# First modulation of a decoder step in pairs of 256-column groups, with x and the first weight chunks loaded first

## Chip, cores and metric

One core of one Trainium2 chip. The metric is device time of the whole program in microseconds (us), median of several executions. In the profile PE is the matrix engine, PEld its weight load, ACT, DVE and POOL are the scalar, vector and GpSimd engines, and SPq is the queue that issues the loads.

## Reference

Two layers, six sub-layers (FFN, mixer, FFN, twice), for 512 prompt tokens and 8 single-token samples. Each sub-layer is modulated by shift, scale and gate from a conditioning vector (9 in all: prompt and samples). Cut to the first sub-layer:

```python
mods = (silu(c) @ w_ada[l] + b_ada[l]).reshape(B, 1, 9, D_MODEL)      # D_MODEL = 1024
sh, sc, g = mods[:, :, 0], mods[:, :, 1], mods[:, :, 2]
f = _swiglu(x * (1.0 + sc) + sh, w_ffn_in[l, 0], w_ffn_out[l, 0])      # D_FF = 2816
x = _layernorm(DEEPNORM_ALPHA * x + 0.5 * g * f, ln_g[l, 0], ln_b[l, 0])
```

## The kernel before

Activations lie as 8 tiles of 128 features by 520 tokens, in two halves of 260. Every float32 product is made of three passes over parts (w_hi·h_hi, w_hi·h_lo, w_lo·h_hi). Weights come in chunks of 128 output columns; ACT cuts w_hi and POOL w_lo from the loaded `raw`, in two buffers. The first modulation is made ahead of everything: six groups of 512 columns of `w_ada` (two of shift, two of scale, two of gate), with the 9 conditioning columns as weights, copied to rows and transposed back. Shift and scale are both whole before tile 0 of the first FFN is modulated; the gate's two groups are interleaved with the first two chunks (`first_products`), whose second chunk lags four tiles. The later modulations (line 799) run 256 columns wide, four feature tiles at a time in four column groups of PE, and the four partial sums are added when they are turned.

Of the kernel before, what the change touches and what calls it, by code (L numbers as in the profile page):

```python
# [22 lines left out]
KT = D // 128  # L23
# [28 lines left out]
AFTER = GROUPS - GATE_GROUP  # L52

# [12 lines left out]
def mod_steps_before(n):  # L66

    return 4 + 7 * (n - 1) if n else 0
# [88 lines left out]
def build_step(nc, a, out, last=NSUB):  # L157
# [10 lines left out]
    with ctx:  # L168
# [38 lines left out]
        ada_rows = put("ada_rows", [9, 4, 512], F32, R_TMP)  # L207
# [4 lines left out]
        ada_first = put("ada_first", [128, 4, KT, 512], F32, R_HID + 4 * KT * NTOK)  # L212
        ada_fifth = put("ada_fifth", [128, KT, 512], F32, R_ADA)
# [243 lines left out]
        def first_ada(g):  # L457

            return ada_fifth[:, :, :] if g == 4 else ada_first[:, g % 5]
# [12 lines left out]
        def modulate_samples(pool, n):  # L472

            m = n % 3
            pool.wait_ge(mod_steps, mod_steps_before(n) + (5 if n else 2))
            if n == 0:
                pool.wait_ge(x_copied, KT + 1)
            for t in range(KT):
                if n:
                    pool.wait_ge(normed, KT * (n - 1) + t + 1)  # L480
                pool.tensor_tensor(two(samp_t[:, t]), x[:, t, :, HP:HT], two(mod[:, m, KT + t, 1:9]), ALU.mult  # L481
                                   ).then_inc(samp_mod, 1)
                pool.wait_ge(samp_mod, KT * n + t + 1)
                pool.tensor_tensor(h32[:, t, :, HP:HT], two(samp_t[:, t]), two(mod[:, m, t, 1:9]), ALU.add
                                   ).then_inc(h32_samp, 1)
                if n and t == 0:
                    centre_tile(pool, KT - 1, 1)
# [3 lines left out]
        def _(sp):  # L491
# [16 lines left out]
            def piece(n, q):  # L508

                if q < NADA:  # L510
                    sp.wait_ge(chunk_used, chunks_before(n, True))
                else:
                    sp.wait_ge(ada_used, MT + 2 * groups_before(n) + q - NADA + 1)
                half, (m, g) = q % 2 * (KT // 2), ada_order(n)[q // 2]
                sp.dma_start(ada_w[:, q % NADA, :, :], ada_view(m)[:, half:half + KT // 2, g * ADA_W:(g + 1) * ADA_W]
                             ).then_inc(ada_full[q // 2 % (NADA // 2)], 16)
# [81 lines left out]
            sp.dma_start(res[:, :], a["t_res"]).then_inc(consts_in, 16)  # L598
# [10 lines left out]
            def first(g):  # L609
                sp.dma_start(first_ada(g), ada_view(0)[:, :, g * 512:(g + 1) * 512]).then_inc(first_full[g], 16)  # L610

            for g in range(2):
                first(g)
            sp.dma_start(x_rows[:, :, :], a["x_prompt"][0].rearrange("(j p) n -> p j n", p=128)).then_inc(x_rows_in, 16)
            sp.dma_start(s_rows[:, :], a["x_sample"][:, 0, :]).then_inc(x_rows_in, 16)
            for g in range(2, 4):
                first(g)
            for k in range(2):
                chunk(k, k, ffn_in[0][:, :, k * DFF:k * DFF + 128], KT)
            first(4)  # L620
            sp.wait_ge(rows_made, 1)
            first(5)
            for n in range(last):
                if n in FFN:
# [3 lines left out]
                    with sp.Fori(1, FT) as i:  # L628
                        body(i)

                    if n == 0:
                        sp.wait_ge(rows_made, 6)
# [61 lines left out]
        def _(pool):  # L694
            def even_pool():

                pool.wait_ge(chunk_used, chunks_before(EVEN) + 28)
# [69 lines left out]
        def _(pe):  # L767
# [13 lines left out]
            def turn_group(n, i):  # L781

                pe.wait_ge(rows_copied, 6 + groups_before(n) + i + 1)
# [36 lines left out]
            def first_products(n, q0, q1):  # L820
# [4 lines left out]
                for u in range(KT + LAG):  # L825
                    for k, t, q in ((0, u, q0), (1, u - LAG, q1)):
# [11 lines left out]
                        if n == 0 and k == 0:  # L838

                            first_rows(4 + t // 4, range(t % 4 * 2, t % 4 * 2 + 2))  # L840


            pe.wait_ge(consts_in, 16)
            pe.wait_ge(rows_in, 16 * 8)
            pe.matmul(ps[:, 4, 256:512], ident, res[:, 0:256], start=True, stop=True)
            for k, r in ((0, 128), (1, 112), (2, 96), (3, 128)):
                mm = pe.transpose(ps[:, 0, k * 128:k * 128 + r], p_rows[0:r, k, :], ident[0:r, 0:r])
            mm.then_inc(params_t, 1)
            def first_rows(g, tiles):


                pe.wait_ge(first_full[g], 16)
                for t in tiles:
                    mm = pe.matmul(ps[0:9, (0, 1, 0, 1, 4, 5)[g], :], c_act[:, t, 0:9], first_ada(g)[:, t, :],
                                   start=t == 0, stop=t == KT - 1)
                if t == KT - 1:
                    mm.then_inc(rows_made, 1)

            def first_turned(g):

                pe.wait_ge(rows_copied, g + 1)
                for q in range(4 * g, 4 * g + 4):
                    pe.transpose(ps[:, 6 if g < 4 else 7, q * 9:q * 9 + 9],
                                 ada_rows[:, g % 4, (q % 4) * 128:(q % 4) * 128 + 128], ident[0:9, 0:9]).then_inc(ada_used, 1)

            pe.wait_ge(cond_ready, 1)
            first_rows(0, range(KT))
            first_rows(1, range(KT))
            first_turned(0)
            first_turned(1)  # L870

# [10 lines left out]
            first_rows(2, range(KT))  # L882
            first_rows(3, range(KT))
            first_turned(2)
            first_turned(3)

# [32 lines left out]
            def even_pe():  # L919
                c0 = chunks_before(EVEN)  # L920

                def body(i):
                    for k in range(2):
                        pe.wait_ge(ev("copied"), 2 * (i * 2 + k - 1))
                        product(c0 + i * 2 + k, k, k, KT, h_hi, h_lo)
                first_products(EVEN, 0, 1)
# [272 lines left out]
            for n in range(last):  # L1199
                if n in FFN:  # L1200
                    f0 = FT * ffns_before(n)

                    def body(i):
                        for j in range(2):
                            for k in range(2):
# [5 lines left out]
                                product(chunks_before(n) + i * 4 + 2 * j + k, k, 2 * j + k, KT, h_hi, h_lo)  # L1211
                    first_products(n, 0, 1)
                    if n == 0:
                        first_turned(4)
                        first_turned(5)
                    pe.wait_ge(mod_steps, mod_steps_before(n + 1))
# [65 lines left out]
        def _(act):  # L1282
# [23 lines left out]
            def group_sums(n, i):  # L1306

                act.wait_ge(ada_used, MT + 2 * groups_before(n) + 2 * i + 2)
# [17 lines left out]
            def modulate_act(n):  # L1326

                m = n % 3
                act.wait_ge(mod_steps, mod_steps_before(n) + (5 if n else 2))
                if n:  # L1330
                    act.wait_ge(ada_used, MT + 2 * groups_before(n))
                for t in range(KT):
                    if n:
                        act.wait_ge(normed, KT * (n - 1) + t + 1)
                    act.activation(h32[:, t, :, 0:HP], x[:, t, :, 0:HP], ACT.Identity, scale=mod[:, m, KT + t, 0:1],
# [223 lines left out]
            act.wait_ge(c_ready, 1)  # L1559
            act.wait_ge(c_blank, 1)  # L1560
            act.activation(c_act[:, :, 0:9], c_t[:, :, :], ACT.Silu).then_inc(cond_ready, 1)

            def copy_rows(g):
                act.wait_ge(rows_made, g + 1)
                act.activation(ada_rows[:, g % 4, :], ps[0:9, (0, 1, 0, 1, 4, 5)[g], :], ACT.Identity).then_inc(rows_copied, 1)

            copy_rows(0)
            copy_rows(1)
# [7 lines left out]
            copy_rows(2)  # L1576
# [3 lines left out]
            copy_rows(3)  # L1580
            modulate_act(0)
            copy_rows(4)
            copy_rows(5)
            act.wait_ge(ada_used, MT)
            for n in range(last):
# [3 lines left out]
                if n in FFN:  # L1589
                    f0 = FT * ffns_before(n)  # L1590

                    def body(i, final):
                        for j in range(2):
# [8 lines left out]
                            act.activation(hid_hi[:, bass.ds(i * 2 + j, 1)].rearrange("p a h c -> p (a h) c"), gated[:, j], ACT.Identity).then_inc(hid_hi_done, 1)  # L1602
                    body(0, False)
# [21 lines left out]
        def _(dve):  # L1625
            def modulation(n):

                m, s0 = n % 3, mod_steps_before(n)
                if n:
                    dve.wait_ge(ada_turned, turned_before(n, 0))  # L1630
                else:
                    dve.wait_ge(ada_used, 2 * KT)
# [5 lines left out]
                if n:  # L1638

                    g, b = (params[:, v + (n - 1) * KT:v + n * KT].unsqueeze(2).to_broadcast([128, KT, 9]) for v in (LN_G, LN_B))  # L1640
                    dve.tensor_tensor(mod_b[:, :, :], scale_m, b, ALU.mult).then_inc(mod_steps, 1)
                    dve.wait_ge(mod_steps, s0 + 3)
                    dve.tensor_tensor(scale_m, scale_m, g, ALU.mult).then_inc(mod_steps, 1)
                    dve.tensor_tensor(shift_m, shift_m, mod_b[:, :, :], ALU.add).then_inc(mod_steps, 1)

            def add_bias(n, q0, q1):
                bias = params[:, n * MT + q0:n * MT + q1].unsqueeze(2).to_broadcast([128, q1 - q0, 9])
                bank, at = turned_at(n, q0 * 128 // ADA_W) if n else (6 if q0 < 2 * KT else 7, 9 * q0)
# [3 lines left out]
            def gate(n):  # L1652
# [3 lines left out]
                else:  # L1656
                    dve.wait_ge(ada_used, MT)
# [5 lines left out]
            def modulate(n):  # L1663

                for t in range(KT):
                    if n:
                        normalise_tile(n - 1, t)
                    if t:
                        low(n, t - 1)
                low(n, KT - 1)  # L1670
# [106 lines left out]
            def even_dve():  # L1777

                dve.wait_ge(ev("fg_cut"), 1)
# [246 lines left out]
            modulation(0)  # L2026
            modulate(0)
            gate(0)
            for n in range(last):
                if n in FFN:  # L2030
                    f0 = FT * ffns_before(n)

                    def body(i):
                        for j in range(2):
                            dve.wait_ge(chunk_used, chunks_before(n) + i * 4 + 2 * j + 2)
                            dve.wait_ge(silu_done, f0 + i * 2 + j + 1)
                            if not (n == 0 and is_first(i)):
# [6 lines left out]
                                              ALU.subtract).then_inc(hid_lo_done, 1)  # L2044
                    loop(dve, n == 0, FT // 2, body)
# [41 lines left out]
```

## Time and profile before

| | |
|---|---|
| median of 3 executions | 2506.71 us (2506.61 to 2509.46) |
| profiled execution, its own time | 2509.35 us |
| span of the profile | 2507.3 us |
| mean granted PE clock | 0.961 of full |
| busy PE / PEld / DVE / ACT / POOL | 2368.5 / 2149.5 / 849.2 / 731.2 / 910.8 us |
| share of the chain that ended last, PE | 60% |

The chain starts at the last instruction and goes back to what released it. Busy times of a pipelined PE have modelled ends. The profiled execution is one run; the median is what counts.

### The profile page before, as it was taken

To read this page: it belongs to the slowest core of one execution; us is meant where nothing else is said; L and a number is where in the kernel's file an instruction comes from. 1 tells how busy PE (TensorE), PEld (TensorE's weight loads), DVE (VectorE), ACT (ScalarE), POOL (GpSimd) and SP (SyncE) were. 2 spreads that over 40 slices of the span, in tenths; PEclk is the share of its full clock that TensorE was granted. 3 is DMA by queue.
4 is the path that set the end of the run, shared out by engine and by line. 5 is a ranking of instruction groups with operands and counts; after the bars stand their busy time and mean duration, and the time that the engine had idled before them with its cause. 6 is when DMAs were issued, how large, how long until landed. Compare 5 with 4: busy or idle time off the path is not lost.

```text
span 2507.3 us, 44451 instructions
## 1 busy us (share of the span) xinstructions
PE 2368.5 (94%) x18470; PEld 2149.5 (86%) x18470; DVE 849.2 (34%) x1014; ACT 731.2 (29%) x1067; POOL 910.8 (36%) x473
## 2 busy tenths in 40 slices
PE   7999999989988998899999999999999997999996
PEld 2799988869974348799999899998879997999996
DVE  1122212336634556422223422221344354222233
ACT  3222222253221332522222342221233224222223
POOL 1244432334330004444443544443344434444443
PEclk9999999989985998899999999999999998999998
DMA  7232366636732432233365223337652322332331
GB/s 286 59 92 88 89 214 204 195 91 178 207 98 86 140 107 70 65 92 92 89 193 171 69 84 92 92 94 240 194 162 77 92 86 60 92 92 88 102 93 46
DMA packets 448317, 298.41 MB, mean 119 GB/s; under 512 B 20102, under 2 KB 422118, under 8 KB 448086
## 3 DMA queue, kind: packets, MB, share of 16 engines
q1 hardware_dynamic: 448214, 296.92, 39.0%
q8 instruction: 78, 1.28, 0.2%
q14 instruction: 25, 0.20, 0.0%
HBM read 291.36 MB, written 5.53 MB: 118 GB/s over the span
## 4 chain that ended last, share of the span: by engine, by line
PE 60%; DVE 5%; POOL 2%; ACT 2%; issue 2%; DMA 0%; DVEq 0%; SPq 0%; ACTq 0%; POOLq 0%
PE ps L776 51%; POOL x L468 1%; PE ps L799 1%; PE ps L1114 1%; DVE sq L1713 1%; PE ps L1068 1%; PE ps L1064 1%; POOL samp_t L481 0%; DVE x L1693 0%; PE ps L1121 0%; PE ps L1089 0%; PE ps L789 0%; DVE h_lo L1679 0%; DVE probs L1896 0%; PE ps L834 0%
## 5 line engine op out<-in xcount | busy, mean ns | idle before, releaser
L718 POOL TENSOR_TENSOR w_lo<-raw,w_hi 128x1024 fp32r<-128x1024 f32 (+1 forms) x303 | 792.3, 2616 | 1270.4 <-ACT w_hi L1346 1270.4
L776 PE MATMUL ps<-h_hi,w_hi 128*128 128x260 f32 x3584 | 725.8, 284 | 18.8 <-POOL w_lo L718 9.5
L776 PE MATMUL ps<-h_hi,w_lo 128*128 128x260 f32 x3584 | 725.0, 284 | 0.0
L776 PE MATMUL ps<-h_lo,w_hi 128*128 128x260 f32 x3584 | 724.3, 284 | 0.0
L1346 ACT ACTIVATE w_hi<-raw 128x1024 fp32r<-128x1024 f32 (+1 forms) x303 | 341.4, 1127 | 1164.5 <-PE ps L776 1082.7
L776 PEld LDWEIGHTS ps<-h_hi,w_hi 128*128 128x128 f32 x3584 | 555.3, 189 | 23.5 <-DVE h_lo L1972 9.6
L776 PEld LDWEIGHTS ps<-h_hi,w_lo 128*128 128x128 f32 x3584 | 555.7, 189 | 0.0
L776 PEld LDWEIGHTS ps<-h_lo,w_hi 128*128 128x128 f32 x3584 | 554.3, 189 | 0.0
L776 PE MATMUL ps<-hid_hi,w_hi 128*128 128x260 f32 x1408 | 294.3, 290 | 0.0
L2039 DVE TENSOR_TENSOR gated<-silu_a,ps 128x520 f32<-128x520 f32 x88 | 61.3, 697 | 657.8 <-PE ps L776 642.4
L776 PE MATMUL ps<-hid_hi,w_lo 128*128 128x260 f32 x1408 | 284.0, 283 | 0.0
L776 PE MATMUL ps<-hid_lo,w_hi 128*128 128x260 f32 x1408 | 283.0, 282 | 0.0
L776 PEld LDWEIGHTS ps<-hid_hi,w_hi 128*128 128x128 f32 x1408 | 216.5, 189 | 39.0 <-issue 38.9
L2042 DVE TENSOR_TENSOR hid_lo<-gated,hid_hi 128x520 f32 (+1 forms) x88 | 207.9, 2362 | 82.5 <-ACT hid_hi L1602 82.5
L776 PEld LDWEIGHTS ps<-hid_lo,w_hi 128*128 128x128 f32 x1408 | 217.5, 189 | 0.0
L776 PEld LDWEIGHTS ps<-hid_hi,w_lo 128*128 128x128 f32 x1408 | 217.1, 189 | 0.0
L1688 DVE SCALAR_TENSOR_TENSOR x<-ps,mod,x 128x512 f32<-128x512 f32 x48 | 36.0, 750 | 444.9 <-PE ps L776 444.8
L1713 DVE TENSOR_TENSOR sq<-x,shift 128x520 f32<-128x520 f32 x48 | 98.1, 2053 | 0.8
L799 PE MATMUL ps<-ada_w,c_act 128*32 128x256 f32 x960 | 73.4, 390 | 4.0 <-DMA ada_w<-w_ada 4.0
L468 POOL TENSOR_TENSOR x<-x,mean 128x520 f32<-128x520 f32 x42 | 55.5, 1351 | 58.2 <-ACT mean L1291 58.2
L740 POOL TENSOR_TENSOR proj<-proj 128x520 f32<-128x520 f32 x4 | 5.1, 1290 | 188.8 <-ACT hn_sq L1468 188.8
L834 PE MATMUL ps<-h_hi,w_hi 128*128 128x260 f32 x112 | 31.4, 368 | 39.5 <-DVE h_lo L1679 38.0
(295 smaller groups left out, 1867.0 us busy)
## 6 DMA issues: line engine op xcount, KB each, us to landing
raw<-w_ffn_in SPq DMA_DIRECT2D x173, 512.0 KB, 3.6
ada_w<-w_ada SPq DMA_DIRECT2D x120, 512.0 KB, 6.3
raw<-w_ffn_out SPq DMA_DIRECT2D x64, 704.0 KB, 4.6
pages<-cache_k SPq DMA_DIRECT2D x64, 256.0 KB, 2.9
pages<-cache_v SPq DMA_DIRECT2D x64, 256.0 KB, 2.9
raw<-w_in_even SPq DMA_DIRECT2D x27, 512.0 KB, 4.5
raw<-w_in_odd SPq DMA_DIRECT2D x23, 512.0 KB, 3.6
ada_first<-w_ada SPq DMA_DIRECT2D x5, 2048.0 KB, 14.2
```

The source lines that it names most:

```text
L468: eng.tensor_tensor(x[:, t], x[:, t], mean[:, :, :], ALU.subtract).then_inc(centred[part], 1)
L718: pool.tensor_tensor(w_lo[:, k, 0:kt, :], raw[:, k, 0:kt, :], w_hi[:, k, 0:kt, :].bitcast(F32), ALU.subtract).then_inc(chunk_cut, chunks)
L776: mm = pe.matmul(ps[:, 2 * q + half, 0:HT], w[:, k, t, :], v[:, kt0 + t, half, :], start=start and t == 0 and step == 0, stop=stop and t = ...
L799: mm = pe.matmul(ps[32 * t:32 * t + 32, bank, 0:ADA_W], c_act[:, at, :], ada_w[:, q % NADA, t, :], start=at < KT // 2, stop=at >= KT // 2)
L834: mm = pe.matmul(ps[:, 2 * q + half, 0:HT], w[:, t, :], v[:, t, half, :], start=t == 0 and step == 0, stop=t == KT - 1 and step == 2)
L1064: pe.matmul(ps[:, u % 2, 0:(j + 1) * 128], proj[r, QF + m, j * 128:(j + 1) * 128], proj[r, KF + m, 0:(j + 1) * 128], start=True, stop=True ...
L1068: pe.matmul(ps[:, u % 2, 0:SEQ - k * 128], proj[r, KR + m, k * 128:(k + 1) * 128], proj[r, QR + m, k * 128:SEQ], start=True, stop=True).th ...
L1346: act.activation(w_hi[:, k, 0:kt, :], raw[:, k, 0:kt, :], ACT.Identity).then_inc(hi_cut, chunks)
L1688: dve.scalar_tensor_tensor(xt[:, :, 0:HP], ps[:, 2 * q:2 * q + 2, 0:HP], g[:, 0:1], xt[:, :, 0:HP], ALU.mult, ALU.add).then_inc(drained, 1)
L1713: dve.tensor_tensor(sq[:, t % 2], x[:, t], shift[:, :, :], ALU.subtract).then_inc(shifted, 1)
L2039: dve.tensor_tensor(gated[:, j], silu_a[:, j], pair(2 * j + 1), ALU.mult).then_inc(gate_done, 1)
L2042: dve.tensor_tensor(hid_lo[:, m].rearrange("p a h c -> p (a h) c"), gated[:, j], hid_hi[:, m].rearrange("p a h c -> p (a h) c").bitcast(F3 ...
```

## The change

The first modulation is made in twelve groups of 256 columns in column groups, like the later ones. Shift and scale groups alternate, so that pair p gives both for tiles 2p and 2p+1, which are modulated as soon as they are there; pairs 1 to 3 are summed inside the first products, whose lag goes from four tiles to three. The four gate groups are loaded behind chunks 2 and 3, and summed inside chunk 2. The order of loads becomes: the needed parts of the constants, x, chunks 0 and 1, parameters, the eight groups of shift and scale, chunks 2 and 3, gate, the rest of the constants. The core of the diff:

```diff
+FIRST_LAG = 3
 def mod_steps_before(n):
-    return 4 + 7 * (n - 1) if n else 0
+    return 7 * n
...
+        first_sums = put("first_sums", [128, GATE_GROUP, ADA_W], F32, R_TMP)
+        gate_sums = put("gate_sums", [128, 2, ADA_W], F32, R_TMP + 16 * NTOK)
...
+        def first_columns(i):
+            g = i % 2 * (GATE_GROUP // 2) + i // 2 if i < GATE_GROUP else i
+            return ada_view(0)[:, :, g * ADA_W:(g + 1) * ADA_W]
+        def first_bank(i):
+            return 5 - i % 2 if i < GATE_GROUP else 7
...
-            pool.wait_ge(mod_steps, mod_steps_before(n) + (5 if n else 2))
             for t in range(KT):
+                pool.wait_ge(mod_steps, mod_steps_before(n) + (5 if n else 2 + t // 2))
...
-            sp.dma_start(res[:, :], a["t_res"]).then_inc(consts_in, 16)
+            for lo, hi in ((0, 384), (1637, 1710)):
+                sp.dma_start(res[:, lo:hi], a["t_res"][:, lo:hi]).then_inc(consts_in, 16)
+            sp.dma_start(x_rows[:, :, :], a["x_prompt"][0].rearrange("(j p) n -> p j n", p=128)).then_inc(x_rows_in, 16)
+            sp.dma_start(s_rows[:, :], a["x_sample"][:, 0, :]).then_inc(x_rows_in, 16)
+            for k in range(2):
+                chunk(k, k, ffn_in[0][:, :, k * DFF:k * DFF + 128], KT)
             # ... parameters ...
+            def first(i):
+                sp.dma_start(first_ada(i), first_columns(i)).then_inc(first_full[i // 2], 16)
+            for i in range(GATE_GROUP):
+                first(i)
...
+                    if n == 0:
+                        body(1)
+                        sp.wait_ge(rows_made, 2)
+                        for i in range(GATE_GROUP, GROUPS):
+                            first(i)
+                        sp.dma_start(res[:, 384:1637], a["t_res"][:, 384:1637]).then_inc(x_rows_in, 16)
...
                 # PE, first_products
+                lag = LAG if n else FIRST_LAG
+                for u in range(KT + lag):
+                    if n == 0 and u in (0, 2, 4):
+                        first_rows(u + 2)
+                        first_rows(u + 3)
...
-                        if n == 0 and k == 0:
-                            first_rows(4 + t // 4, range(t % 4 * 2, t % 4 * 2 + 2))
+                    if n == 0 and u in (0, 2, 4):
+                        first_turned(u + 2)
+                        first_turned(u + 3)
+            def first_rows(i):
+                if i % 2 == 0:
+                    pe.wait_ge(first_full[i // 2], 32)
+                for t in range(KT):
+                    r = 32 * (t % 4)
+                    mm = pe.matmul(ps[r:r + 32, first_bank(i), 0:ADA_W], c_act[:, t, :], first_ada(i)[:, t, :],
+                                   start=t < KT // 2, stop=t >= KT // 2)
+                mm.then_inc(rows_made, 1)
+            def first_turned(i):
+                pe.wait_ge(rows_copied, i + 1)
+                if i in (4, 6):
+                    pe.wait_ge(mod_steps, i // 2)
+                bank, at = first_turned_at(i)
+                for u in range(2):
+                    mm = pe.matmul(ps[:, bank, at + u * 9:at + u * 9 + 9], first_kept(i)[:, u * 128:(u + 1) * 128], four_parts,
+                                   start=True, stop=True)
+                mm.then_inc(ada_used, 1)
+            def first_gates(t):
+                i = GATE_GROUP + t - 1
+                if GATE_GROUP < i <= GROUPS:
+                    first_turned(i - 1)
+                if GATE_GROUP <= i < GROUPS:
+                    first_rows(i)
...
                 # DVE
+            def first_modulation(p):
+                dve.wait_ge(ada_used, 2 * p + 2)
+                dve.wait_ge(mod_steps, 1)
+                bias = params[:, 0:MT].rearrange("p (s q) -> p s q", s=3)[:, 0:2, 2 * p:2 * p + 2]
+                dve.tensor_tensor(mod[:, 0].rearrange("p (s q) c -> p s q c", s=3)[:, 0:2, 2 * p:2 * p + 2],
+                                  ps[:, 6 + p % 2, 0:36].rearrange("p (s q c) -> p s q c", s=2, q=2),
+                                  bias.unsqueeze(3).to_broadcast([128, 2, 2, 9]), ALU.add).then_inc(mod_steps, 1)
```

On ACT, the rows of a pair are copied just ahead of the modulation of its tiles, and the gate's rows behind the first `hid_hi`. PE makes the x transposes first, then the first pair, and waits for the gate ahead of chunk 3.

## Rows read from the trace of the kernel before

**Rows 1.** PE by stretch: stretch, length, busy (instructions), granted clock, DMA share, GB/s.

```profile
13.26:28.80 15.54, 15.54 (x33) 1.00 1.04 388
...
35.51:49.41 13.90, 13.90 (x35) 1.00 1.01 367
...
53.55:90.00 36.45, 32.78 (x152) 0.93 0.04 13
```

**Rows 2.** Costliest groups of the page: the later modulations' column-grouped sums.

```profile
L799 PE MATMUL ps<-ada_w,c_act 128*32 128x256 f32 x960 | 73.4, 390 | 4.0 <-DMA ada_w<-w_ada 4.0
```

**Rows 3.** Timeline around chunk 2: start, duration, engine, line, operation.

```profile
83.63 1.06 ACT L1346 ACTIVATE w_hi<-raw 128x1024 fp32r<-128x1024 f32 x1 [3.80 <-PE ps L863]
...
84.76 5.16 POOL L718 TENSOR_TENSOR w_lo<-raw,w_hi 128x1024 fp32r<-128x1024 f32 x2 [28.63 <-ACT w_hi L1346]
...
87.26 0.48 PE L776 MATMUL ps<-h_hi,w_hi 128*128 128x260 f32 x2 [3.67 <-POOL w_lo L718]
...
94.79 1.06 ACT L1346 ACTIVATE w_hi<-raw 128x1024 fp32r<-128x1024 f32 x1 [8.15 <-PE ps L776]
```

More of the change, by code:

```diff
@@ L206, in build_step @@
         early_lo = put("early_lo", [128, KT, 128], F32R, R_ADA + 8192)
-        ada_rows = put("ada_rows", [9, 4, 512], F32, R_TMP)
+        first_sums = put("first_sums", [128, GATE_GROUP, ADA_W], F32, R_TMP)
+        gate_sums = put("gate_sums", [128, 2, ADA_W], F32, R_TMP + 16 * NTOK)
         x_rows = put("x_rows", [128, 4, D], F32, R_H)
@@ L211, in build_step @@
         s_rows = put("s_rows", [NS, D], F32, R_H + 16384 + 2048)
-        ada_first = put("ada_first", [128, 4, KT, 512], F32, R_HID + 4 * KT * NTOK)
-        ada_fifth = put("ada_fifth", [128, KT, 512], F32, R_ADA)
+        ada_first = put("ada_first", [128, GATE_GROUP, KT, ADA_W], F32, R_HID + 4 * KT * NTOK)
+        ada_gate = put("ada_gate", [128, 2, KT, ADA_W], F32, R_ADA)
         h32 = put("h32", [128, KT, 2, HT], F32, R_HID)
@@ L455, in ada_view, with first_ada, first_turned_at, first_kept @@
             return w_view(a["w_ada"][n // 3])[:, :, (n % 3) * MT * 128:(n % 3 + count) * MT * 128]
-        def first_ada(g):
-            return ada_fifth[:, :, :] if g == 4 else ada_first[:, g % 5]
+        def first_columns(i):
+            g = i % 2 * (GATE_GROUP // 2) + i // 2 if i < GATE_GROUP else i
+            return ada_view(0)[:, :, g * ADA_W:(g + 1) * ADA_W]
+        def first_ada(i):
+            return ada_gate[:, i - GATE_GROUP] if i in (GATE_GROUP, GATE_GROUP + 1) else ada_first[:, i % (GATE_GROUP + 2)]
+        def first_bank(i):
+            return 5 - i % 2 if i < GATE_GROUP else 7
+        def first_turned_at(i):
+            return (6 + i // 2 % 2, i % 2 * 18) if i < GATE_GROUP else (6, 36 + (i - GATE_GROUP) * 18)
+        def first_kept(i):
+            return first_sums[:, i] if i < GATE_GROUP else gate_sums[:, i % 2]
         def centre(eng, n, part):
@@ L512, in piece @@
                 else:
-                    sp.wait_ge(ada_used, MT + 2 * groups_before(n) + q - NADA + 1)
+                    sp.wait_ge(ada_used, GROUPS + 2 * groups_before(n) + q - NADA + 1)
                 half, (m, g) = q % 2 * (KT // 2), ada_order(n)[q // 2]
@@ L608, in _ @@
                 sp.dma_start(p_rows[r:r + src.shape[0], k, :], src).then_inc(rows_in, 16)
[L609 to L622, printed above, removed]
+            def first(i):
+                sp.dma_start(first_ada(i), first_columns(i)).then_inc(first_full[i // 2], 16)
+            for i in range(GATE_GROUP):
+                first(i)
             for n in range(last):
@@ L627, in body @@
                             chunk(chunks_before(n) + i * 2 + k, k, ffn_in[n][:, :, bass.ds(i * 128 + k * DFF, 128)], KT)
-                    with sp.Fori(1, FT) as i:
+                    if n == 0:
[4 more added lines that the diff above has]
+                        sp.dma_start(res[:, 384:1637], a["t_res"][:, 384:1637]).then_inc(x_rows_in, 16)
+                    with sp.Fori(1 if n else 2, FT) as i:
                         body(i)
                     if n == 0:
-                        sp.wait_ge(rows_made, 6)
+                        sp.wait_ge(rows_made, GROUPS)
                     q, total = 0, 2 * GROUPS * len(ADAS[n])
@@ L695, in even_pool @@
             def even_pool():
+                pool.wait_ge(x_rows_in, 48)
                 pool.wait_ge(chunk_used, chunks_before(EVEN) + 28)
@@ L781, in turn_group @@
             def turn_group(n, i):
-                pe.wait_ge(rows_copied, 6 + groups_before(n) + i + 1)
+                pe.wait_ge(rows_copied, GROUPS + groups_before(n) + i + 1)
                 m, g = ada_order(n)[i]
@@ L824, in first_products @@
                 second_hi, second_lo = (early_hi, early_lo) if n else (w_hi[:, 1], w_lo[:, 1])
-                for u in range(KT + LAG):
-                    for k, t, q in ((0, u, q0), (1, u - LAG, q1)):
+                lag = LAG if n else FIRST_LAG
[3 more added lines that the diff above has]
+                        first_rows(u + 3)
+                    for k, t, q in ((0, u, q0), (1, u - lag, q1)):
                         if not 0 <= t < KT:
@@ L837, in first_products @@
                             mm.then_inc(chunk_used, 1)
-                        if n == 0 and k == 0:
-                            first_rows(4 + t // 4, range(t % 4 * 2, t % 4 * 2 + 2))
-            pe.wait_ge(consts_in, 16)
-            pe.wait_ge(rows_in, 16 * 8)
-            pe.matmul(ps[:, 4, 256:512], ident, res[:, 0:256], start=True, stop=True)
-            for k, r in ((0, 128), (1, 112), (2, 96), (3, 128)):
-                mm = pe.transpose(ps[:, 0, k * 128:k * 128 + r], p_rows[0:r, k, :], ident[0:r, 0:r])
@@ L848, in _ @@
[L848 to L870, printed above, removed]
+                    if n == 0 and u in (0, 2, 4):
[9 more added lines that the diff above has]
+                mm.then_inc(rows_made, 1)
@@ L872, in _ @@
+            pe.wait_ge(consts_in, 32)
+            pe.matmul(ps[:, 4, 256:512], ident, res[:, 0:256], start=True, stop=True)
             pe.wait_ge(x_rows_in, 32)
@@ L881, in _ @@
             mm.then_inc(x_t, 1)
[L882 to L885, printed above, removed]
+            pe.wait_ge(rows_in, 16 * 8)
+            for k, r in ((0, 128), (1, 112), (2, 96), (3, 128)):
+                mm = pe.transpose(ps[:, 0, k * 128:k * 128 + r], p_rows[0:r, k, :], ident[0:r, 0:r])
+            mm.then_inc(params_t, 1)
+            pe.wait_ge(cond_ready, 1)
+            pe.wait_ge(x_copied, KT + 1)
+            first_rows(0)
+            first_rows(1)
+            first_turned(0)
+            first_turned(1)
             def shift_sums(n):
@@ L925, in body @@
                         product(c0 + i * 2 + k, k, k, KT, h_hi, h_lo)
+                pe.wait_ge(x_rows_in, 48)
                 first_products(EVEN, 0, 1)
@@ L1210, in body @@
                                     pe.wait_ge(gate_done if k else silu_done, f0 + i * 2 + j - 1)
-                                product(chunks_before(n) + i * 4 + 2 * j + k, k, 2 * j + k, KT, h_hi, h_lo)
+                                gates = n == 0 and is_first(i) and k == 0
+                                if n == 0 and is_first(i) and k == 1:
+                                    pe.wait_ge(mod_steps, mod_steps_before(1))
+                                product(chunks_before(n) + i * 4 + 2 * j + k, k, 2 * j + k, KT, h_hi, h_lo,
+                                        between=first_gates if gates else None)
                     first_products(n, 0, 1)
[L1213 to L1216, printed above, removed]
+                    if n:
+                        pe.wait_ge(mod_steps, mod_steps_before(n + 1))
                     loop(pe, True, FT // 2, body)
@@ L1306, in group_sums @@
             def group_sums(n, i):
-                act.wait_ge(ada_used, MT + 2 * groups_before(n) + 2 * i + 2)
+                act.wait_ge(ada_used, GROUPS + 2 * groups_before(n) + 2 * i + 2)
                 act.activation(ada_sums[:, i % 2, :], ps[:, group_bank(n, i), 0:ADA_W], ACT.Identity).then_inc(rows_copied, 1)
@@ L1328, in modulate_act @@
                 m = n % 3
-                act.wait_ge(mod_steps, mod_steps_before(n) + (5 if n else 2))
                 if n:
-                    act.wait_ge(ada_used, MT + 2 * groups_before(n))
+                    act.wait_ge(mod_steps, mod_steps_before(n) + 5)
+                    act.wait_ge(ada_used, GROUPS + 2 * groups_before(n))
                 for t in range(KT):
@@ L1334, in modulate_act @@
                         act.wait_ge(normed, KT * (n - 1) + t + 1)
+                    elif t % 2 == 0:
+                        copy_rows(t)
+                        copy_rows(t + 1)
+                        act.wait_ge(mod_steps, 2 + t // 2)
                     act.activation(h32[:, t, :, 0:HP], x[:, t, :, 0:HP], ACT.Identity, scale=mod[:, m, KT + t, 0:1],
@@ L1557, in second_product, with copy_rows @@
                     body(i)
[L1559 to L1568, printed above, removed]
+            def copy_rows(i):
+                act.wait_ge(rows_made, i + 1)
+                if i >= GATE_GROUP + 2:
+                    act.wait_ge(ada_used, i - 1)
+                act.activation(first_kept(i), ps[:, first_bank(i), 0:ADA_W], ACT.Identity).then_inc(rows_copied, 1)
+            act.wait_ge(eps_ready, 1)
+            act.activation(root_try[:, :], eps_ln[:, :], ACT.Silu)
             for t in range(KT):
@@ L1575, in _ @@
                            ACT.Identity).then_inc(x_copied, 1)
-            copy_rows(2)
+            act.wait_ge(c_ready, 1)
+            act.wait_ge(c_blank, 1)
+            act.activation(c_act[:, :, 0:9], c_t[:, :, :], ACT.Silu).then_inc(cond_ready, 1)
             act.wait_ge(x_copied, KT + 1)
@@ L1579, in _ @@
                 cut(0, k, k, KT)
-            copy_rows(3)
             modulate_act(0)
-            copy_rows(4)
-            copy_rows(5)
-            act.wait_ge(ada_used, MT)
+            act.wait_ge(ada_used, GATE_GROUP)
             for n in range(last):
@@ L1602, in body @@
                             act.activation(hid_hi[:, bass.ds(i * 2 + j, 1)].rearrange("p a h c -> p (a h) c"), gated[:, j], ACT.Identity).then_inc(hid_hi_done, 1)
+                            if n == 0 and is_first(i) and j == 0:
+                                for g in range(GATE_GROUP, GROUPS):
+                                    copy_rows(g)
                     body(0, False)
@@ L1628, in modulation @@
                 m, s0 = n % 3, mod_steps_before(n)
[L1629 to L1632, printed above, removed]
+                dve.wait_ge(ada_turned, turned_before(n, 0))
                 add_bias(n, 0, 2 * KT)
@@ L1637, in modulation @@
                 dve.wait_ge(mod_steps, s0 + 2)
[L1638 to L1644, printed above, removed]
+                g, b = (params[:, v + (n - 1) * KT:v + n * KT].unsqueeze(2).to_broadcast([128, KT, 9]) for v in (LN_G, LN_B))
+                dve.tensor_tensor(mod_b[:, :, :], scale_m, b, ALU.mult).then_inc(mod_steps, 1)
+                dve.wait_ge(mod_steps, s0 + 3)
+                dve.tensor_tensor(scale_m, scale_m, g, ALU.mult).then_inc(mod_steps, 1)
+                dve.tensor_tensor(shift_m, shift_m, mod_b[:, :, :], ALU.add).then_inc(mod_steps, 1)
+            def first_modulation(p):
[5 more added lines that the diff above has]
+                                  bias.unsqueeze(3).to_broadcast([128, 2, 2, 9]), ALU.add).then_inc(mod_steps, 1)
             def add_bias(n, q0, q1):
                 bias = params[:, n * MT + q0:n * MT + q1].unsqueeze(2).to_broadcast([128, q1 - q0, 9])
-                bank, at = turned_at(n, q0 * 128 // ADA_W) if n else (6 if q0 < 2 * KT else 7, 9 * q0)
+                bank, at = turned_at(n, q0 * 128 // ADA_W) if n else first_turned_at(GATE_GROUP)
                 dve.tensor_tensor(mod[:, n % 3, q0:q1], ps[:, bank, at:at + 9 * (q1 - q0)].rearrange("p (q c) -> p q c", c=9),
@@ L1656, in gate @@
                 else:
-                    dve.wait_ge(ada_used, MT)
+                    dve.wait_ge(ada_used, GROUPS)
                 add_bias(n, 2 * KT, MT)
@@ L1669, in modulate @@
                         low(n, t - 1)
+                    if n == 0 and t % 2 == 0:
+                        first_modulation(t // 2)
                 low(n, KT - 1)
@@ L1777, in even_dve @@
             def even_dve():
+                dve.wait_ge(x_rows_in, 48)
                 dve.wait_ge(ev("fg_cut"), 1)
@@ L2025, in _ @@
             dve.tensor_copy(c_t[:, :, :], params[:, C_AT:C_AT + 72].rearrange("p (b t) -> p t b", b=9)).then_inc(c_ready, 1)
-            modulation(0)
+            scale_bias = params[:, KT:2 * KT]
+            dve.tensor_scalar(scale_bias, scale_bias, 1.0, None, ALU.add).then_inc(mod_steps, 1)
             modulate(0)
-            gate(0)
             for n in range(last):
@@ L2044, in body @@
                                               ALU.subtract).then_inc(hid_lo_done, 1)
+                            if n == 0 and is_first(i) and j == 0:
+                                gate(0)
                     loop(dve, n == 0, FT // 2, body)
```

## Prediction

> PE is the bound almost everywhere (94% busy), but at the start the engine does dear work that the change makes cheap. The six first-modulation groups of 512 columns cost 15.54 us for the first pair and 13.90 us for the second [rows 1], and the last two stretch the first product over most of 53.55 to 90.00 us, a further 13.9 us by the price of the second pair. That is 43.3 us of PE time. The later modulations already use column groups: 60 groups of 256 columns took 73.4 us busy [rows 2], 1.22 us each, so twelve cost 14.7 us. PE saves about 28.6 us.
>
> The start then becomes bound by loads. At the 388 GB/s of 13.26 to 28.80 us [rows 1], constants, x, two chunks and the parameters (3.65 MB) are in by about 12 us, the four pairs of shift and scale (2.1 MB each) at 17.4, 22.9, 28.3 and 33.7 us. Behind the last pair stand its sums (2.4 us), tile 4 of the first product (1.4), the turn and bias (0.7), then scaling and cutting of tile 6 (2.5), tiles 6 and 7 (2.8) and three lagging tiles (2.0): about 45.5 us. The third chunk's cut takes 1.06 us on ACT and half of 5.16 us on POOL [rows 3] and is partly hidden, so PE starts it near 47 us instead of 87.26 us [rows 3]. Inside it the four gate groups add 4.9 us and the turns 1.2; by 47.4 us they are loaded. With 5.7 us of product and 1.5 us for a lower clock (it was 0.93 in 53.55 to 90.00 [rows 1]), it ends near 60.3 us. Before, ACT's cut that waits for its end began at 94.79 us [rows 3]. This gives 34.5 us; all behind it should shift unchanged, as its loads and cuts keep their distance.
>
> It ends on the other side most likely if the column groups here do not overlap and PE, idle between pairs, holds the low clock: 41 us of sums at half speed and the waits for loads would eat the gain, for about 2513 us.
>
> I predict 2472 us, range 2463 to 2485; chances 0.96 faster by over 0.2%, 0.03 within 0.2%, 0.01 slower by over 0.2%.

## The result and the profile after

The changed kernel takes 2476.93 us (median of 4, 2474.07 to 2479.31) against 2506.66 us (median of 4, 2503.64 to 2509.46) for the kernel before: 29.7 us less, ratio 0.9881 with the 95% interval 0.9864 to 0.9898. The profiled execution took 2477.3 us, its span is 2475.5 us, the mean granted clock 0.961.

First the busy times of the page after, then its group of the later modulations' sums, which answers to [rows 2]:

```profile
PE 2340.4 (95%) x18590; PEld 2150.9 (87%) x18590; DVE 850.8 (34%) x1017; ACT 734.0 (30%) x1074; POOL 903.7 (37%) x473
...
L821 PE MATMUL ps<-ada_w,c_act 128*32 128x256 f32 x960 | 73.2, 389 | 3.1 <-DMA ada_w<-w_ada 3.1
```

PE is busy 28.1 us less than before; the later sums cost what they did (73.4 us before). Where the time of the start went is read from the timeline after: start, duration, engine, line, operation. These are the sums of the four pairs, the start of the third chunk (which answers to 87.26 us in [rows 3]) and ACT's cut behind its end (94.79 us in [rows 3]):

```profile
21.98 3.64 PE L874 MATMUL ps<-ada_first,c_act 128*32 128x256 f32 x32 [3.66 <-DMA ada_first<-w_ada]
...
28.01 1.93 PE L874 MATMUL ps<-ada_first,c_act 128*32 128x256 f32 x32 [1.13 <-DMA ada_first<-w_ada]
...
35.32 2.68 PE L874 MATMUL ps<-ada_first,c_act 128*32 128x256 f32 x32 [2.84 <-DMA ada_first<-w_ada]
...
42.00 1.93 PE L874 MATMUL ps<-ada_first,c_act 128*32 128x256 f32 x32
...
54.99 0.51 PE L798 MATMUL ps<-h_hi,w_hi 128*128 128x260 f32 x2 [0.79 <-POOL w_lo L740]
...
67.31 1.06 ACT L1386 ACTIVATE w_hi<-raw 128x1024 fp32r<-128x1024 f32 x1 [3.11 <-PE ps L798]
```

Below, "the third chunk is done", or the mark, means the start of this cut of ACT. It comes 27.5 us earlier than before. Behind it both kernels run the same 18160 matmuls. Before and after, PE by stretch: stretch, length, busy (instructions), granted clock, DMA share, GB/s. The kernel before:

```profile
94.79:2507.30 2412.51, 2293.08 (x18160) 0.96 0.39 116
```

The changed kernel:

```profile
0.00:17.70 17.70, 8.55 (x42) 1.00 0.79 258
17.70:42.00 24.30, 16.67 (x156) 0.79 1.11 349
42.00:54.99 12.99, 11.19 (x108) 1.00 1.05 353
54.99:67.31 12.32, 12.32 (x130) 1.00 0.37 114
...
67.31:2475.50 2408.19, 2291.67 (x18160) 0.96 0.38 116
```

The part behind the third chunk differs by 4.3 us between these two executions, with the same work in it. In the experiments below it ranged from 2403.3 to 2412.2 us, with no order by what was changed; a few microseconds of any one time are of that kind. The mark of the third chunk is therefore the sharper reading, the median time the one that counts. The mark has a limit too: it is read from one profiled execution of each kernel, so how far it moves from execution to execution is not measured.

PE's waits in the first 80 us after show that loads now hold the start. The columns are what was waited for, us in total, times, longest:

```profile
PE ps L874 <- DMA ada_first<-w_ada: 7.6, 3, 3.7
PE ps L904 <- DMA s_rows<-x_sample: 5.6, 1, 5.6
PE ps L898 <- DMA res<-t_res: 3.4, 1, 3.4
PE ps L860 <- DVE h_lo L1726: 1.0, 1, 1.0
PE ps L798 <- POOL w_lo L740: 0.8, 1, 0.8
```

### The profile page after: what moved, and what is told of

It is laid out like the page before. It is cut to its first block, busy times and chain, and to the rows that moved or that the text cites. A ratio compares the mean times of both kernels' runs of the same rounds, so it can differ in the third digit from the quotient of the medians.

```text
span 2475.5 us, 44744 instructions
## 1 busy us (share of the span) xinstructions
PE 2340.4 (95%) x18590; PEld 2150.9 (87%) x18590; DVE 850.8 (34%) x1017; ACT 734.0 (30%) x1074; POOL 903.7 (37%) x473
## 4 chain that ended last, share of the span: by engine, by line
PE 61%; DVE 5%; POOL 2%; ACT 2%; issue 2%; DMA 0%; DVEq 0%; POOLq 0%; SPq 0%; ACTq 0%
PE ps L798 52%; POOL x L487 1%; PE ps L821 1%; PE ps L1148 1%; DVE sq L1760 1%; PE ps L1102 1%; PE ps L1098 1%; PE ps L860 0%; DVE x L1740 0%; PE ps L1155 0%; PE ps L1123 0%; POOL samp_t L500 0%; PE ps L811 0%; DVE probs L1944 0%; DVE h_lo L1726 0%
## 6 DMA issues: line engine op xcount, KB each, us to landing
ada_first<-w_ada SPq DMA_DIRECT2D x10, 1024.0 KB, 11.8
```

## Experiments

The question was which part of the change pays: the column groups, or the order (x first, pairs, gate in the third chunk). Two kernels make each alone, two ask why the loads came later than forecast, two split the order.

### Column groups alone

The kernel before, its order kept:

```diff
-                    mm = pe.matmul(ps[0:9, (0, 1, 0, 1, 4, 5)[g], :], c_act[:, t, 0:9], first_ada(g)[:, t, :],
-                                   start=t == 0, stop=t == KT - 1)
+                    r = 32 * (t % 4)
+                    mm = pe.matmul(ps[r:r + 32, (0, 1, 0, 1, 4, 5)[g], :], c_act[:, t, :], first_ada(g)[:, t, :],
+                                   start=t < KT // 2, stop=t >= KT // 2)
```

and turned with `four_parts`, a matrix that adds the four partial sums as they are transposed.

> The kernel before with one thing of the change: its six 512-column groups are summed in column groups (four feature tiles side by side, partial sums added when turned). Loads, their order, whole shift and scale ahead of tile 0, and the gate inside the first two chunks stay as before. Theory A (cheap sums are the main gain; once they are cheap the loads bound the start in either order): PE loses about 29 us of its 43.3 us of sums, the third chunk starts near 59 us instead of 87.26 us, and the kernel takes about 2479 us, within 4 us of the changed kernel. Theory B (the order is the main gain: x first, tiles modulated by pairs, gate later): with the old order the loads of all of shift and scale and the modulation behind them hold the start, so the cheap sums alone bring under 12 us, about 2495 us or more.

Measured: 2494.4 us, ratio to before 0.9951 (0.9931 to 0.9972), about 12 us less. The third chunk is done at 82.61 us, 12.2 us earlier. So theory A missed: the cheap sums alone do not bring it. Theory B's figure, 2495 us, is near, and its reason is looked at below. First the line of before at which shift and scale are whole:

```profile
50.54 0.31 DVE L1649 TENSOR_TENSOR mod<-ps,params 128x144 f32<-128x144 f32 x1 [40.52 <-PE ps L863]
```

The timeline of this kernel:

```profile
18.82 1.92 PE L855 MATMUL ps<-ada_first,c_act 128*32 128x512 f32 x16 [1.69 <-DMA ada_first<-w_ada]
...
36.37 2.46 PE L855 MATMUL ps<-ada_first,c_act 128*32 128x512 f32 x16 [3.33 <-DMA ada_first<-w_ada]
...
42.75 0.31 DVE L1650 TENSOR_TENSOR mod<-ps,params 128x144 f32<-128x144 f32 x1 [32.62 <-PE ps L864]
...
46.11 0.77 PE L834 MATMUL ps<-h_hi,w_hi 128*128 128x260 f32 x2 [3.40 <-DVE h_lo L1680]
...
71.28 1.06 ACT L1347 ACTIVATE w_hi<-raw 128x1024 fp32r<-128x1024 f32 x1 [4.84 <-PE ps L864]
...
74.91 0.77 PE L776 MATMUL ps<-h_hi,w_hi 128*128 128x260 f32 x2 [3.67 <-POOL w_lo L718]
...
82.61 1.06 ACT L1347 ACTIVATE w_hi<-raw 128x1024 fp32r<-128x1024 f32 x1 [8.31 <-PE ps L776]
```

A 512-column group here takes 1.92 us at the full clock, against 6.95 us (half of 13.90 us) before, but PE waits for loads, 9.5 us in three waits. Shift and scale are whole at 42.75 us, no product may start before, and the cut of the third chunk waits for the gate's turn at 71.28 us, with PE idle for 3.67 us behind it. The third chunk's product then runs at a granted clock of 0.76, as it did before (0.77).

### The order alone

The changed kernel with its groups summed in nine columns, one feature tile after the other:

```diff
-                    r = 32 * (t % 4)
-                    mm = pe.matmul(ps[r:r + 32, first_bank(i), 0:ADA_W], c_act[:, t, :], first_ada(i)[:, t, :],
-                                   start=t < KT // 2, stop=t >= KT // 2)
+                    mm = pe.matmul(ps[0:9, first_bank(i), 0:ADA_W], c_act[:, t, 0:9], first_ada(i)[:, t, :],
+                                   start=t == 0, stop=t == KT - 1)
```

> The changed kernel with its twelve 256-column groups summed in nine columns of PE over all eight feature tiles, one tile after the other, and turned from nine rows; order of loads, pairs and place of the gate stay as changed. By the rows of before a group of 256 columns then costs about 3.5 us instead of 1.0. Theory A: the eight groups of shift and scale add 19 us less what hides in 7.6 us of waits for loads, the gate groups add 9.5 us: third chunk starts near 67 us instead of 54.99 us, about 2498 us. Theory B: the pairs hide most of it under loads: at most 8 us slower than the changed kernel, 2485 us or less.

Measured: 2504.5 us, ratio to before 0.9987 (0.9973 to 1.0), about 3 us less than before, with an interval from nothing to 7 us; the third chunk is done at 94.22 us, 0.6 us earlier. Theory B missed by far: without cheap sums the order brings next to nothing, and theory A's 2498 us was too low as well. Its sums:

```profile
22.00 9.17 PE L873 MATMUL ps<-ada_first,c_act 128*9 128x256 f32 x32 [3.55 <-DMA ada_first<-w_ada]
...
32.18 7.07 PE L873 MATMUL ps<-ada_first,c_act 128*9 128x256 f32 x32
...
42.02 7.08 PE L873 MATMUL ps<-ada_first,c_act 128*9 128x256 f32 x32
...
52.56 7.08 PE L873 MATMUL ps<-ada_first,c_act 128*9 128x256 f32 x32
...
94.22 1.06 ACT L1385 ACTIVATE w_hi<-raw 128x1024 fp32r<-128x1024 f32 x1 [3.42 <-PE ps L798]
```

From the second pair on PE waits for no load: the 7.07 us of a pair exceed the 6 us in which one loads, so the engine is the bound again. The two halves are not additive: 12.2 us and 0.6 us each by itself, 27.5 us together.

### Parameters ahead of x

The eight parameter loads moved ahead of x and the two chunks:

```diff
+            for k, r, src in parts:
+                sp.dma_start(p_rows[r:r + src.shape[0], k, :], src).then_inc(rows_in, 16)
             sp.dma_start(x_rows[:, :, :], a["x_prompt"][0].rearrange("(j p) n -> p j n", p=128)).then_inc(x_rows_in, 16)
...
-            for k, r, src in parts:
-                sp.dma_start(p_rows[r:r + src.shape[0], k, :], src).then_inc(rows_in, 16)
```

> The changed kernel with the eight small parameter loads issued ahead of x and the first two chunks instead of behind them. In the changed kernel the DMA moved 236 GB/s from 10.26 to 17.70 us, where these loads were issued, against 366 GB/s before it. Theory A (late loads of shift and scale made the gain smaller than forecast, part of it from this gap): the gap closes, the first pair's sums start about 2.5 us earlier than 21.98 us and all later pairs with them, so that the third chunk starts 2 to 3 us earlier than 54.99 us, about 2474.5 us. Rival (clock and PE work set the pairs, not the loads): third chunk within 1 us of 54.99 us, no change of the time.

Measured: 2481.86 us (4 runs, 2474.30 to 2483.65), ratio to before 0.9897 (0.9878 to 0.9915), the third chunk done at 67.21 us, against 67.31 us. The gap did not close, it moved: its stretches are

```profile
0.00:10.00 10.00, 1.22 (x2) 1.00 0.49 139
10.00:17.70 7.70, 3.58 (x16) 1.00 1.07 371
17.70:41.91 24.21, 20.02 (x180) 0.86 1.10 350
```

The first 10 us move 139 GB/s instead of 272, x comes later (its transposes start at 14.12 us instead of 10.26 us), and the last pair's sums start at 41.91 us, against 42.00 us in the changed kernel:

```profile
41.91 1.93 PE L874 MATMUL ps<-ada_first,c_act 128*32 128x256 f32 x32 [0.68 <-DMA ada_first<-w_ada]
```

The small loads cost about as much in either place; by an estimate from the rates, 236 instead of 366 GB/s over 7.44 us is a loss of some 2.6 us, and 139 instead of 272 GB/s over 10 us one of some 3.6 us. Theory A's remedy failed. The median is 4.9 us above that of the changed kernel, but the two intervals against before overlap and the marks are 0.1 us apart, so no loss is shown either.

### Rows of 2 KB

Each load of the first modulation takes four feature tiles by 512 columns (the sums then use wrong weights, so only its times are of use):

```diff
-                sp.dma_start(first_ada(i), first_columns(i)).then_inc(first_full[i // 2], 16)
+                sp.dma_start(first_flat(i), ada_view(0)[:, i % 2 * 4:i % 2 * 4 + 4, i // 2 * 512:i // 2 * 512 + 512]).then_inc(first_full[i // 2], 16)
```

> The changed kernel with each of the twelve loads of the first modulation taken as four feature tiles by 512 columns instead of eight by 256: the same bytes in pieces of 2 KB instead of 1 KB, so the weights of the first modulation are not the right ones; nothing else changes. Theory A (part of the late loads is the rate: 348 GB/s here, 388 GB/s with the 2 KB rows of before): rate back at 380 to 390 GB/s, pairs 5.4 us apart instead of 6.0, third chunk 2 to 3 us earlier, about 2474.5 us. Rival (the rate is set by something else, such as what PE, ACT and POOL do meanwhile): rate stays at 348 GB/s and the third chunk starts within 1 us of 54.99 us.

Measured: 2476.7 us, ratio to before 0.987 (0.9852 to 0.9888). The stretch up to the last pair's sums and the cut behind the third chunk:

```profile
17.70:39.48 21.78, 16.99 (x157) 0.76 1.06 384
```

```profile
64.79 1.06 ACT L1389 ACTIVATE w_hi<-raw 128x1024 fp32r<-128x1024 f32 x1 [3.11 <-PE ps L801]
```

The rate rises from 349 to 384 GB/s and the third chunk is done 2.5 us earlier, as theory A said. The median time did not fall with it: its part behind the third chunk took 2412.2 us in the profiled execution, 2408.2 us after the change. The mark shows the cost of the short rows; a gain in time from longer ones is not shown.

### Pairs undone

The changed kernel, but all of shift and scale summed and given its bias ahead of tile 0 and of the first product:

```diff
             first_turned(1)
+            for i in range(2, GATE_GROUP, 2):
+                first_rows(i)
+                first_rows(i + 1)
+                first_turned(i)
+                first_turned(i + 1)
...
-                    if n == 0 and u in (0, 2, 4):
-                        first_rows(u + 2)
-                        first_rows(u + 3)
...
-                dve.wait_ge(ada_used, 2 * p + 2)
+                dve.wait_ge(ada_used, GATE_GROUP)
```

> The changed kernel without its pairs: same loads in the same order, same column groups, same place of the gate, but all eight groups of shift and scale are summed, turned and given their bias before tile 0 is modulated and before the first product starts. Done so far: the column groups alone take 12.2 us off the time at which the third chunk is done (94.79 to 82.61 us), the order alone 0.6 us, both together 27.5 us. Theory C (the missing 15 us come from several parts of the order, the pairs are the smaller one: only 3.6 us of products ran before the last pair's sums at 42.00 us): first product at about 47 us, paced by ACT and PE at 1.4 us a tile, third chunk done at about 72 us instead of 67.31 us, so the kernel takes 4 to 6 us more than the changed one, about 2482 us. Theory D (modulating by pairs under the loads is where the 15 us come from): third chunk done near 80 us, about 2490 us or more.

Measured: 2486.13 us, ratio to before 0.9925 (0.9908 to 0.9941), the third chunk done at 73.78 us, 6.5 us later than with the pairs:

```profile
41.32 1.93 PE L868 MATMUL ps<-ada_first,c_act 128*32 128x256 f32 x32 [0.91 <-DMA ada_first<-w_ada]
...
47.00 0.77 PE L857 MATMUL ps<-h_hi,w_hi 128*128 128x260 f32 x2 [2.63 <-DVE h_lo L1724]
...
73.78 1.06 ACT L1384 ACTIVATE w_hi<-raw 128x1024 fp32r<-128x1024 f32 x1 [3.11 <-PE ps L798]
```

That is near theory C's 72 us; theory D's 80 us is not reached. The median is 9.2 us above that of the changed kernel, where theory C had 4 to 6 us. Of this the mark explains 6.5 us; the rest is within the few microseconds by which the part behind it varies.

### Old order, column groups, gate in the third chunk

```diff
-                        if n == 0 and k == 0:
-                            first_rows(4 + t // 4, range(t % 4 * 2, t % 4 * 2 + 2))
...
+            def first_gates(t):
+                if t in (1, 2):
+                    first_rows(4, range(4 * t - 4, 4 * t))
+                if t == 3:
+                    first_turned(4)
+                if t in (3, 4):
+                    first_rows(5, range(4 * t - 12, 4 * t - 8))
+                if t == 5:
+                    first_turned(5)
```

with the copies on ACT behind the first `hid_hi`, the gate's bias behind the first `hid_lo` (the two parts of the first FFN's hidden values), and PE's wait for it ahead of the fourth chunk.

> The kernel before with its six groups of 512 columns in column groups, and its two gate groups moved from the first two chunks into the third, ahead of the wait that now stands before the fourth; loads, their order and whole shift and scale stay as before. Theory C (the gate's place matters once the sums are cheap): 8.8 us of sums and 1.85 us of turns leave the first two chunks, the cut of the third chunk no longer waits for them (it cost PE 3.67 us), and some 6.5 us come back inside the third chunk: that chunk is done near 75.5 us instead of 82.61 us, about 2487 us. Theory D (the place of the gate only moves the same work, the pairs bring the rest): third chunk done at 81 us or later, about 2493 us.

Measured: 2485.24 us, ratio to before 0.9922 (0.9905 to 0.9938). The modulation starts at 41.45 us, the third chunk without a wait, and it is done at 72.59 us:

```profile
41.45 0.31 DVE L1664 TENSOR_TENSOR mod<-ps,params 128x144 f32<-128x144 f32 x1 [31.27 <-PE ps L873]
...
56.34 1.06 ACT L1358 ACTIVATE w_hi<-raw 128x1024 fp32r<-128x1024 f32 x1 [2.20 <-PE ps L835]
...
59.92 0.51 PE L777 MATMUL ps<-h_hi,w_hi 128*128 128x260 f32 x2
...
72.59 1.06 ACT L1358 ACTIVATE w_hi<-raw 128x1024 fp32r<-128x1024 f32 x1 [3.43 <-PE ps L777]
```

Theory C, and more than it expected: 10.0 us between the two marks (82.61 and 72.59 us). Not all of it is the gate's place: 1.3 us were there at 41.45 us already, where the two kernels still do the same work and the other one had run its last 512-column group at a lower clock (2.46 us instead of 1.92 us). From here to the changed kernel 5.3 us are left for pairs, narrower groups, load order and the shorter lag together.

The stretches behind the modulation show one more thing in these 5.3 us:

```profile
41.45:45.00 3.55, 0.00 (x0) 0.50 1.05 408
45.00:50.00 5.00, 4.54 (x20) 0.50 1.09 368
50.00:55.00 5.00, 5.00 (x39) 0.88 0.13 39
```

PE waits 4.05 us for the first tile and then starts the first product at the low clock, while the changed kernel ran at a granted clock of 1.00 from 42.00 to 67.31 us. The first 13 records of the product take 5.84 us, where 13 later ones take 3.1 us: by this estimate more than 2 us of the 5.3 us are clock.

## Why the prediction was right in direction and mechanism, and too large

Predicted were 2472 us (34.5 us less); measured 2476.93 us (29.7 us less, ratio 0.9881).

**The main cause of the measured gain** is that the sums of the first modulation became cheap on PE, together with the gate's move out of the way of the third chunk of weights in the first FFN. Neither alone gives it. The mark used here is the time at which the product of that chunk is done (ACT's cut that waits for it starts), 94.79 us before. Column groups alone in the old order bring 12.2 us (82.61), the gate's move into the third chunk on top of them some 9 to 10 us (72.59), and pairs, narrower groups, load order and lag the last 5.3 us (67.31). In time: 2494.4 us, 2485.24 us and 2476.93 us, from medians of 2506 to 2508 us before. The new order without the column groups, so with the gate later but dear sums, brought 0.6 us at that mark (2504.5 us in all). Single executions of one kernel lay up to 14 us apart, so the sizes of the steps are taken at the mark; it is read from one execution of each kernel, and two kernels with the same work up to the modulation of the first tile (42.75 and 41.45 us) were already 1.3 us apart at that point.

**PE's saving: right.** The sums of 43.3 us were to cost 14.7 us, a saving of 28.6 us; PE's busy time fell by 28.1 us, 26.7 us of it ahead of the mark (75.4 to 48.7 us). The twelve groups took 14.5 us: 10.2 us for the eight of shift and scale, of which some ran at the low clock, and 1.07 us for each of the gate. A 512-column group that cost 6.95 us (half of 13.90 us) took 1.92 us in column groups, 3.6 times less. The Trainium skill, "TensorEngine Tiling (Array Packing)", section Theoretical Speedup, gives up to 4 times where the small dimension is at most 32, as the 32 stationary columns are here; by that, the trace agrees.

**The start becomes bound by loads: right.** PE waited 7.6 us in three waits for `w_ada` and 5.6 us for x. It explains why the saving of PE alone is not the gain: with column groups in the old order PE was busy 18.9 us less up to the mark (75.4 to 56.5 us) and the third chunk came only 12.2 us sooner, since PE waited 9.5 us for `w_ada` and shift and scale were whole at 42.75 us instead of 50.54 us.

**When the loads are in: the mis-sized step.** The last pair was forecast at 33.7 us, from 3.65 MB in by about 12 us and 2.1 MB each at 388 GB/s. Its sums began at 42.00 us, 8.3 us later. With the pairs undone and the same loads, PE waited for that pair until 41.32 us, so it lands near there, 7.6 us late; in the changed kernel PE was still at work on products until 42.00 us, which is the other 0.7 us. The 7.6 us have three parts, by estimates from the rates in the traces. The first 17.7 us moved 4.57 MB (258 GB/s) where 388 GB/s from 2.5 us on would have moved 5.90 MB: 3.4 us. The rows are 1 KB instead of 2 KB and the rate 349 instead of 388 GB/s: 8.39 MB in 24.0 us instead of 21.6 us, 2.4 us; with 2 KB rows alone it was 384 GB/s and the last sums began at 39.48 us. The rest, about 2 us, is volume: by 41.32 us the DMA had moved 12.8 MB (4.57 MB and 23.62 us at 349 GB/s), where the loads up to this pair are 12.0 MB. Whose bytes the other 0.8 MB are is not shown; the next two weight chunks were issued from 30.98 us on. The part of the loss in the first 17.7 us that belongs to the small parameter loads can't be won by issuing them ahead of x: the last sums then began at 41.91 us and the third chunk was done at 67.21 us.

**From the last pair to the third chunk: right.** 11.8 us were forecast (33.7 to 45.5), 12.2 us passed (42.0 to 54.2). The wait for the cut, put near 1.5 us, was 0.79 us.

**The third chunk with the gate in it: nearly right.** 4.9 us of sums, 1.2 us of turns (transposes of the sums), 5.7 us of product and 1.5 us for a lower clock make 13.3 us; it took 12.32 us, at a granted clock of 1.00. So the 1.5 us for the clock were not needed here, and the other terms were 0.5 us too small. Together the steps give the 7.0 us by which the mark came later than forecast (67.31 instead of 60.3 us): 8.3 us late at the last pair, 0.4 us more behind it, 0.7 us less of wait and 1.0 us less in the third chunk. That the last three take 1.3 us off the error is luck.

**All behind shifts unchanged: right in kind.** Both run 18160 matmuls behind the mark, in 2412.51 and 2408.19 us. These 4.3 us have no counterpart in the work; the same stretch took 2403.3 to 2412.2 us in kernels that differ only ahead of it. The spread of the times goes in part with the clock: of fifteen executions of the kernel before, the two slowest (2511.23 and 2515.78 us) had a mean granted clock of 0.959, the three fastest (2501.51 to 2503.05 us) one of 0.964 or 0.965. So the net is: 27.5 us at the mark where 34.5 us were forecast, and some 2 us more in the medians, which that spread can explain and which is luck. In the six other kernels the gain in the medians differed from that at the mark by 1.0 to 2.6 us, to either side.

**The named way to the other side** (no overlap in the column groups, low clock, 2513 us) did not come. Half of it was tried: with no column groups in the new order the kernel took 2504.5 us, still not slower than before. Its pairs took 7.07 us at the full clock, which makes 42 us for six, so the 41 us that this case named are the price at the full clock and not, as it said, at half speed; how it came to 2513 us it did not say. The low clock did come, in part: 0.79 between 17.7 and 42 us. It cost little, as PE waited for loads behind the slowed sums (1.13 us ahead of the second pair, 2.84 us ahead of the third).

Two of the theories made after the result fell as well. That the cheap sums alone would give nearly all (2479 us) was wrong by 15 us, as it overlooked that the gate's sums, its turns and the cut that waited for them still stood in front of the third chunk. That the order is the gain was wrong by 20 us. They release each other: without cheap sums PE needs 7.07 us for a pair that loads in 6 us, without the later gate the cheap sums wait behind loads and a turn.

What stays open: how the last 5.3 us divide between load order, lag, narrower groups and pairs. Part of them goes by the clock: in the old order with column groups and the gate later, PE waited 4.05 us for the first modulated tile and began the first product at a granted clock of 0.50 (45 to 50 us), which by an estimate from the records of that product costs more than 2 us; the changed kernel had 1.00 from 42.00 to 67.31 us. With the pairs undone in the new order the third chunk was done 6.5 us later (73.78 us, 2486.13 us in all), which is more than the 5.3 us; the load order alone may thus cost a little, but it was not tried by itself.

## What to carry to other kernels

Before a start-up product is made cheaper, list what else must be whole before the next stage: when PE's work falls under the loads, each microsecond saved is a wait until what the next stage does not need (here the gate) is taken out of its way. Price a load stage with the rate at the row length that the new loads will have and with the rate of the start, not with the best stretch of the old one. Judge small gains at a mark close to the change: 2.5 us that the trace showed there could not be seen in the time.

## What the runs showed of the hardware

Halving the contiguous rows of a load from 2 KB to 1 KB took its rate from 384 to 349 GB/s with the same bytes. Eight small loads, 0.24 MB in all, were issued from 6.39 to 13.63 us, behind 3.4 MB of other loads (nearly at the head of the queue, in the kernel before, their issue took 4.0 us, 1.18 to 5.13 us); the DMA ran at 236 GB/s from 10.26 to 17.70 us, against 366 GB/s in the 6.84 us ahead of it. Issued ahead of the large loads they left it at 139 GB/s over the first 10 us, against 272 GB/s. The Trainium skill, "DMA: Bandwidth & Descriptors", section Bandwidth, says that transfers under 64 KB are descriptor-dominated; by that rule, the trace agrees in direction, as six of these eight loads are of 4 to 32 KB and the other two of 64 KB.

In the changed kernel the sums of a pair took 3.64 us from 21.98 us on and 1.93 us from 28.01 and 42.00 us on, with the same instructions. The stretches (columns as above, with PEld, DVE, ACT and POOL behind PE):

```profile
17.70:21.98 4.28, 0.63 (x6) 0.44 (x5) 1.14 (x6) 2.49 (x5) 1.20 (x1) 0.69 1.10 348
21.98:28.01 6.03, 4.89 (x41) 2.84 (x41) 0.20 (x1) 1.60 (x4) 4.06 (x6) 0.66 1.10 348
28.01:35.32 7.31, 4.47 (x52) 3.49 (x52) 2.80 (x5) 5.29 (x9) 0.92 (x5) 1.00 1.10 351
```

Before the first of them PE had waited 3.66 us for the load; the granted clock there is a mix of the two levels, 2.4 and 1.2 GHz, and the sums ran at the lower one. The Trainium skill, "TensorE: Matmul & The Clock Gate", section What's actually happening, names 1.2 GHz as the clock of an idle or cold array and 2.4 GHz as that of a busy one; by that, the trace agrees, and the price here was 1.7 us of PE for the first pair, most of which the wait for the next load took up again. The granted clock of the profile does not show every such place: with column groups in the old order the first 512-column group took 3.64 us from 13.49 us on and the second 1.92 us, both in stretches given as 1.00. There the durations are the better sign.
